# Gate and up projections with tokens in the rows in every block, their product turned by DMA transposes of 16-bit planes

**Profiler page.** One profiled execution on the slowest core, in us unless ns is written; L12 is line 12 of the kernel. 1 busy time (PEld: TensorE's weight loads), 2 busy tenths in 40 slices (PEclk: granted clock), 3 DMA queues, 4 the chain that ended last, 5 costly groups with the idle time before them and its releaser, 6 DMA issues.

```text
span 414.5 us, 6151 instructions
## 1 busy us (share of the span) xinstructions
PE 406.9 (98%) x2192; PEld 332.8 (80%) x2192; DVE 279.5 (67%) x504; ACT 244.3 (59%) x433; POOL 33.1 (8%) x72
## 2 busy tenths in 40 slices
PE   8999999999999999999999999999999999999994
PEld 4788788877777777778888888888888888888883
DVE  3863965877766789837759766777777777545434
ACT  5663973578767757644558864665555665545422
POOL 3120020021222112210000000000000000000000
PEclk9999999999999999999999999999999999999998
DMA  8999993637445323458565358366655556666002
GB/s 288 393 338 364 378 353 108 202 101 242 165 119 188 101 103 124 172 177 291 158 189 172 108 156 285 103 203 202 202 181 168 173 189 202 202 202 201 3 0 101
DMA packets 52401, 78.83 MB, mean 190 GB/s; under 512 B 2076, under 2 KB 29256, under 8 KB 52376
## 3 DMA queue, kind: packets, MB, share of 16 engines
q1 hardware_dynamic: 50472, 73.52, 53.8%
q0 software_dynamic: 1344, 4.43, 3.4%
q10 hardware_dynamic: 560, 0.56, 0.4%
HBM read 77.43 MB, written 1.07 MB: 189 GB/s over the span
## 4 chain that ended last, share of the span: by engine, by line
PE 90%; DMA 7%; DVE 1%; ACT 1%; issue 0%; ACTq 0%; DVEq 0%
PE acc L1616 18%; PE acc L1265 17%; PE acc L1267 16%; PE acc L1266 16%; PE acc L1618 9%; DMA raw<-in_w_in 5%; PE ob L1508 3%; PE sbank L1457 3%; PE ptb L1471 2%; DMA gx<-in_gx 2%; PE acc L1579 1%; PE acc L1580 1%; PE acc L1585 1%; DVE wl L856 1%; PE acc L1306 1%; PE acc L1310 0%
## 5 line engine op out<-in xcount | busy, mean ns | idle before, releaser
L522 ACT ACTIVATE wh<-raw 128x1024 fp32r<-128x1024 f32 (+1 forms) x126 | 130.3, 1045 | 49.1 <-PE acc L1267 30.9
L856 DVE TENSOR_TENSOR wl<-raw,wh 128x1024 fp32r<-128x1024 f32 (+1 forms) x86 | 102.1, 1199 | 49.1 <-ACT wh L522 48.9
L1616 PE MATMUL acc<-xlh,wh 128*128 128x512 f32 x320 | 113.3, 399 | 0.0
L1618 PE MATMUL acc<-xlh,wl 128*128 128x256 f32 x320 | 89.9, 281 | 0.0
L1265 PE MATMUL acc<-wh,xlh 128*128 128x512 f32 (+1 forms) x192 | 76.4, 398 | 0.5 <-DVE wl L856 0.5
L1267 PE MATMUL acc<-wh,xlh 128*128 128x512 f32 (+1 forms) x192 | 73.6, 383 | 0.0
L1266 PE MATMUL acc<-wl,xlh 128*128 128x512 f32 (+1 forms) x192 | 73.4, 382 | 0.0
L1616 PEld LDWEIGHTS acc<-xlh,wh 128*128 128x128 f32 x320 | 60.1, 188 | 14.9
L1618 PEld LDWEIGHTS acc<-xlh,wl 128*128 128x128 f32 x320 | 60.5, 189 | 0.0
L854 DVE TENSOR_TENSOR wl<-raw,wh 128x1024 fp32r<-128x1024 f32 x40 | 48.6, 1221 | 9.2 <-ACT wh L522 9.2
L1265 PEld LDWEIGHTS acc<-wh,xlh 128*128 128x128 f32 x192 | 36.1, 188 | 10.1 <-issue 4.0
(11 more groups left out here) (211 smaller groups left out, 505.9 us busy)
## 6 DMA issues: line engine op xcount, KB each, us to landing
raw<-in_w_in SPq DMA_DIRECT2D x18, 1024.0 KB
raw<-in_w_ffn_gate SPq DMA_DIRECT2D x22, 512.0 KB
raw<-in_w_ffn_up SPq DMA_DIRECT2D x22, 512.0 KB
raw<-in_w_ffn_down SPq DMA_DIRECT2D x22, 512.0 KB
raw<-in_w_mix_out SPq DMA_DIRECT2D x4, 1024.0 KB
raw<-in_w_mem_kv SPq DMA_DIRECT2D x2, 1024.0 KB
raw<-in_w_nsa_o SPq DMA_DIRECT2D x2, 1024.0 KB
raw<-in_w_in SPq DMA_DIRECT2D x3, 512.0 KB, 7.2
```

The lines of the kernel that those rows point to most:

```text
L522: nc.scalar.activation(dst, src if features else src[:, :, 0:w], ACT.Copy).then_inc(hi_done, 1)
L856: nc.vector.tensor_tensor(wl[:, k, :, 0:w], src[:, :, 0:w], wh[:, k, :, 0:w].bitcast(F32), ALU.subtract).then_inc(lo_done, 1)
L1616: nc.tensor.matmul(acc[:, 1 - c, gu], h[:, kk, gu], xlh[:, k].rearrange("p h n -> p (h n)"), start=(k == 0), stop=False)
L1618: ins = nc.tensor.matmul(acc[:, 1 - c, gu, SEQ:2 * SEQ], l[:, kk, gu], xh[:, k], start=False, stop=(k == KD - 1))
```

**Starting point.**

| | before |
|---|---|
| time, median of 3 runs | 416.06 us (415.95 to 416.11) |
| span of the profiled execution | 414.5 us |
| TensorE busy | 406.9 us (98%) |
| VectorE busy | 279.5 us (67%) |
| ScalarE busy | 244.3 us (59%) |
| GpSimd busy | 33.1 us (8%) |
| mean granted TensorE clock | 0.997 |
| DMA, sync queue's share of 16 engines | 53.8% |

**Task.**

```python
def reference(x, mem, ...):
    for l in range(DEPTH):          # DEPTH = 1, BATCH = 1, SEQ = 256, D_MODEL = 1024, D_FF = 2816
        h = rms_norm(x, pre_mix_g[l])
        mem_n = rms_norm(mem, mem_norm_g[l])
        y = hybrid_mixer(h, mem_n, rel_bias, ...)
        x = x + rms_norm(y, post_mix_g[l])
        h = rms_norm(x, pre_ffn_g[l])
        f = (jax.nn.silu(h @ w_ffn_gate[l]) * (h @ w_ffn_up[l])) @ w_ffn_down[l]
        x = x + rms_norm(f, post_ffn_g[l])
    return x
```

**Modification.** All 11 blocks have tokens in the rows of their result, with `xh` and `xl` as stationary factors and products of 512 columns, as in the other projections. ScalarE applies Silu with the row statistic as its scale, and VectorE multiplies, both straight from PSUM. GpSimd copies the float32 product into two planes of 16 bits (`planes`), one DMA transpose on the sync queue turns both planes into `crossed`, and two GpSimd copies interleave them again into `at`, in float32. ScalarE and VectorE split `at` into `ah` and `al`, two blocks later. The transpose of block i stands in the sync queue behind the first half of the load of block i + 4, and behind loads of the down projection for the last four. The loop of the sync queue is unrolled. `planes`, `crossed` and `at` lie where `oh` and `ol` were.

```diff
@@ -124,18 +126,7 @@
 
 def unit_of(v):
 
-    w = v - V_GU
-    if 4 <= w < 4 * GU_BLOCKS:
-        return U_GU + w // 4 * 2 + w % 2, w % 4 // 2
     return v // 2, v % 2
-
-
-def is_features(v):
-    return 4 <= v - V_GU < 4 * GU_BLOCKS
-
-
-def holds_features(u):
-    return not isinstance(u, int) or U_GU + 2 <= u < U_DOWN
 
...
@@ -203,8 +194,13 @@
         gates = sb("gates", [P, TILES, 3 * D])
         with ExitStack() as s:
             w1 = sb("w1", [P, 2, PAIRS, CMP_HID], F32, s)
-        oh = sb("oh", [P, 8, SEQ], F32R)
-        ol = sb("ol", [P, 8, SEQ], F32R)
+        with ExitStack() as s:
+            oh = sb("oh", [P, 8, SEQ], F32R, s)
+            ol = sb("ol", [P, 8, SEQ], F32R, s)
+        planes = sb("planes", [P, 2, TILES, GU_W], U16)
+        crossed = sb("crossed", [P, 2, TILES, GU_W // P, P], U16)
+        at = sb("at", [P, 2, GU_W // P, SEQ])
+        sb("above_at", [P, 2048])
         late = ExitStack()
...
-            def free_slot(u, half):
+            def free_slot(u):
                 if isinstance(u, int) and u < RAW:
                     return
                 d = u - RAW
-                freed_at = 4 * d + 4 if isinstance(d, int) and d < 2 else 2 * d + (7 if holds_features(d) and half == 0 else 6)
-                sp.wait_ge(lo_done, freed_at)
+                sp.wait_ge(lo_done, 4 * d + 4 if isinstance(d, int) and d < 2 else 2 * d + 2 + IN_PIECES)
 
             def unit(u, slot, parts):
-                free_slot(u, slot % 2)
+                free_slot(u)
                 for dst, src in parts:
                     sp.dma_start(dst, src).then_inc(loaded[slot], 32 // len(parts))
 
@@ -430,19 +416,26 @@
                     plain(u, w_mix, 4 * half, SLICE * n)
                     u += 1
 
-            def gate_up(i, j):
+            def gate_up(i, j, between=None):
 
                 for half in range(2):
                     u, slot = U_GU + 2 * i + half, (2 * j + half) % RAW
                     unit(u, slot, [(raw[:, slot, :, GU_W * c:GU_W * c + GU_W],
-                                    w[:, 4 * half:4 * half + 4, bass.ds(i * GU_W, GU_W)])
+                                    w[:, 4 * half:4 * half + 4, GU_W * i:GU_W * i + GU_W])
                                    for c, w in enumerate((w_gate, w_up))])
-
-            for i in range(3):
-                gate_up(i, i % 2)
-            with nc.sync.Fori(0, (GU_BLOCKS - 3) // 2) as it:
-                for j in range(2):
-                    gate_up(it * 2 + (3 + j), 1 - j)
+                    if half == 0 and between is not None:
+                        cross(between)
+
+            def cross(i):
+
+                sp.wait_ge(planes_done, i + 1)
+                if i:
+                    sp.wait_ge(at_done, i)
+                sp.dma_start_transpose(crossed[:].rearrange("p h t f n -> p (h t f) n"),
+                                       planes[:].rearrange("p h t n -> p (h t n)")).then_inc(crossed_d, 16)
+
+            for i in range(GU_BLOCKS):
+                gate_up(i, i % 2, None if i < 4 else i - 4)
             for j in range(2 * KF // 4):
                 u = U_DOWN + j
                 cut = []
@@ -450,6 +443,8 @@
                     n, k = divmod(4 * j + c, KF)
                     cut.append((raw[:, u % RAW, c:c + 2, :], w_down[:, k:k + 2, SLICE * n:SLICE * n + SLICE]))
                 unit(u, u % RAW, cut)
+                if j % 2 == 0 and j < 8:
+                    cross(GU_BLOCKS - 4 + j // 2)
 
             for t in range(TILES):
                 for n in range(2):
...
@@ -502,6 +497,23 @@
                 pool.wait_ge(ev[t], B_MIX + 2)
             nc.gpsimd.dma_start(gpost[:], bass.AP(a["post_ffn_g"].tensor, 0, [[0, P], [1, D]])).then_inc(gpostd, 16)
 
+            def turn_block(i, j):
+
+                pool.wait_ge(prod_done, 2 * i + 2)
+                if i:
+                    pool.wait_ge(crossed_d, 16 * i)
+                nc.gpsimd.tensor_copy(planes[:], act_tok.bitcast(U16).rearrange("p t (n h) -> p h t n", h=2)).then_inc(planes_done, 1)
+                pool.wait_ge(crossed_d, 16 * i + 16)
+                if i > 1:
+                    pool.wait_ge(al_done, i - 1)
+                for h in range(2):
+                    ins = nc.gpsimd.tensor_copy(at[:, j].bitcast(U16).rearrange("p f (t n h) -> p h t f n", t=TILES, h=2)[:, h],
+                                                crossed[:, h])
+                ins.then_inc(at_done, 1)
+
+            for i in range(GU_BLOCKS):
+                turn_block(i, i % 2)
+
 
...
@@ -761,77 +771,51 @@
                 block, w = divmod(FFN_AHEAD + s, 4)
                 parity = (j + block) % 2
                 v = V_GU + FFN_AHEAD + s + 4 * i
-                hi(v, w % FFN_SUBS, 2 * parity + w % 2, w // 2, SLICE, (U_GU // RAW + 1) * 32 + (i + (block - parity)) * 16, v - FFN_SUBS, True)
-
-            def silu_tokens():
+                hi(v, w, 2 * parity + w // 2, w % 2, SLICE, (U_GU // RAW + 1) * 32 + (i + (block - parity)) * 16, v - FFN_SUBS)
+
+            def silu_of(i, j):
 
                 for t in range(TILES):
                     if t == 0:
-                        act.wait_ge(acc0_done, B_GU + 1)
+                        act.wait_ge(acc0_done, i + (B_GU + 1))
                     else:
-                        act.wait_ge(mm_done, V_GU + 4)
-                    nc.scalar.activation(silu[:, t], acc[:, B_GU % 2, t, 0:GU_W], ACT.Silu,
+                        act.wait_ge(mm_done, i * 4 + (V_GU + 4))
+                    if not isinstance(i, int) or i:
+                        act.wait_ge(prod_done, 2 * i + (t - 1))
+                    nc.scalar.activation(silu[:, t], acc[:, j, t, 0:GU_W], ACT.Silu,
                                          scale=rstd[:, 3, t:t + 1]).then_inc(silu_done, 1)
 
-            def ah_turned():
-
-                act.wait_ge(at_done, 1)
-                nc.scalar.activation(ah[:, 0:2, :], ptb[:], ACT.Copy).then_inc(ah_done, 1)
-
-            def second_halves(i, c):
-
-                act.wait_ge(mm_done, i * 4 + (V_GU + 2 * c + 2))
-                if not isinstance(i, int) or i > 1:
-                    act.wait_ge(al_done, 2 * i + (c - 2))
-                nc.scalar.activation(glu[:, c], acc[:, 1 - c, :, SEQ:2 * SEQ], ACT.Copy).then_inc(copy_done, 1)
-
-            def silu_features(i, c):
-
-                act.wait_ge(gate_done, 2 * i + (c - 1))
-                nc.scalar.activation(silu[:, c], silu[:, c], ACT.Silu).then_inc(silu_done, 1)
-
-            def ah_features(i, c):
-
-                act.wait_ge(prod_done, 2 * i + (c + 1))
-                nc.scalar.activation(ah[:, bass.ds(i * 2 + c, 1), :], act_tok[:, c:c + 1], ACT.Copy).then_inc(ah_done, 1)
+            def ah_of(i, j):
+
+                act.wait_ge(at_done, i + 1)
+                nc.scalar.activation(ah[:, bass.ds(i * 2, 2), :], at[:, j], ACT.Copy).then_inc(ah_done, 1)
 
             def ffn_act(i, j, parts=None):
 
+                silu_of(i - 1, 1 - j)
                 for s in range(4):
-                    block, c = (i - 1, 1) if s < 2 else (i, 0)
-                    if s % 2 == 0:
-                        second_halves(block, c)
                     if parts is None:
                         ffn_hi(i, j, s)
                     elif s < len(parts):
                         hi_to(parts[s])
-                    (silu_features, ah_features)[s % 2](block, c)
+                    if s == 2 and (not isinstance(i, int) or i >= 2):
+                        ah_of(i - 2, j)
 
             act.wait_ge(rstd_done, 5)
-            silu_tokens()
-            hi_to(FFN_PARTS[0][1])
-            act.wait_ge(rowr_pe, 1)
-            nc.scalar.activation(rowr[:], sbank[:, 0, 0:SEQ], ACT.Copy).then_inc(rowr_done, 1)
-            ah_turned()
-            second_halves(1, 0)
-            hi_to(FFN_PARTS[0][2])
-            silu_features(1, 0)
-            hi_to(FFN_PARTS[0][3])
-            ah_features(1, 0)
-            ffn_act(2, 0, FFN_PARTS[1])
+            for i in range(1, 3):
+                ffn_act(i, i % 2, FFN_PARTS[i - 1])
             with nc.scalar.Fori(0, (GU_BLOCKS - 5) // 2) as it:
                 for j in range(2):
                     ffn_act(it * 2 + (3 + j), 1 - j)
             split[0] = V_GU + 4 * (GU_BLOCKS - 2) + FFN_AHEAD
             for i in (GU_BLOCKS - 2, GU_BLOCKS - 1):
                 ffn_act(i, i % 2, [split[0] + s for s in range(4)])
-            second_halves(GU_BLOCKS - 1, 1)
-            hi_to(V_DOWN + FFN_AHEAD)
-            silu_features(GU_BLOCKS - 1, 1)
-            hi_to(V_DOWN + 1 + FFN_AHEAD)
-            ah_features(GU_BLOCKS - 1, 1)
+            silu_of(GU_BLOCKS - 1, (GU_BLOCKS - 1) % 2)
+            nc.scalar.preload_act_table(ACT.Sqrt)
             hi_to(V_DOWN + 2 + FFN_AHEAD)
-            nc.scalar.preload_act_table(ACT.Sqrt)
+            ah_of(GU_BLOCKS - 2, (GU_BLOCKS - 2) % 2)
+            hi_to(V_DOWN + 6 + FFN_AHEAD)
+            ah_of(GU_BLOCKS - 1, (GU_BLOCKS - 1) % 2)
             for n in range(2):
```

(160 more changed lines are left out.)

**Effect.** Change in run time: -1.2%.

The new kernel takes 411.33 us (411.26 to 411.44), the old one beside it 416.09 us; the ratio is 0.9879, 95% interval 0.9861 to 0.9897. That is faster by 4.76 us.

A forecast was written before the change was run, and what follows sets the result against it. The prediction took TensorE to bound the kernel where the change acts; 4.2 us from wider products and about 0.65 us from six transposes gave 416.06 - 4.9 = 411.2 us, with 411.3 us likeliest and a range of 410 to 427 us.

The forecast's parts named there:

- TensorE bounds this part: Feed-forward: TensorE is busy in every slice at full granted clock, so its pace sets the end unless a new wait starves it.
- fewer and wider products on TensorE: Ten turned blocks: 48 products of 512 columns replace 32 pairs of 512 and 256, saving 0.4 us a block, 4.2 us.
- Six transposes less on TensorE: Six small transposes on TensorE go, saving about 0.65 us, judged by four that the chain times at 0.44 us.
- Relief of VectorE and ScalarE buys nothing: VectorE and ScalarE lose sums, second halves and gate scaling, but neither was the limit; no saving counted.
- The round of the turned product fits in a block: Per block, GpSimd copies of 3.8 us and a transpose taken as a 2.1 us store: 5.9 us within 10.9 us.
- The last turned product hides behind the down projection: At the end, the last block's turned product is needed only ten down-projection steps of 2.7 us after the block.
- The way to slower: Strided GpSimd copies or a transpose holding the weight queue pace ten blocks at 12 us or more: about 425 us; slower 0.38.
- the row of strided copies that the forecast feared: GpSimd's bias table copies: 212 ns more for 64 more elements, 1 us fixed; 9.8 us for the round's three copies.

**Why the prediction was right, and the one term it mis-sized.**

The forecast was 411.3 us, with 410 to 427 us as the range, and the kernel took 411.33 us. The gain comes from TensorE: its ten blocks need 480 products of 512 columns at 0.227 us each, where they had 320 pairs of 512 and 256 columns at 0.353 us and six transposes, and they last 108.8 us instead of 113.7 us. The old kernel took 416.41 us beside the runs told below, and 416.31 us beside the two with three and five DMA transposes a block.

**TensorE bounds this part.** Right. It is busy in every slice of the feed-forward part before and after, at full granted clock (2.4 GHz). It waits for nothing there in either kernel. With GpSimd's copies and the DMA transposes left out altogether, and zeros in place of the turned product, the kernel takes 411.45 us, the same within the noise.

**Main cause: fewer and wider products on TensorE.** Forecast: 48 products of 512 columns at 0.227 us instead of 32 pairs of 512 and 256 columns at 0.353 us, 0.4 us a block, 4.2 us in ten blocks. The columns streamed are equal, 24,576 a block; the pair takes 0.353 us where one and a half wide products take 0.340 us. Measured: the ten blocks went from 113.7 us to 108.8 us. With the low-weight product cut in two again in the new layout, and nothing else changed, the kernel takes 415.70 us, the ten blocks 113.0 us and a pair again 0.3535 us. So it is the number and width of the products, not which operand is stationary. Sixteen products more a block cost 0.42 us, which is an estimate of 26 ns for each. Every product comes with a load of its stationary factor, so the runs do not tell the cost of one more product from that of one more load, or from that of alternating widths. The Trainium skill ("TensorE: Matmul & The Clock Gate", the section "Wait — 56ns, not 53.3ns?") says that a warm matmul pays about 2.5 ns on top of its columns, seen on another type. The direction agrees: at equal columns, fewer products are cheaper. The size here is larger: 512 columns at 2.4 GHz are 213.3 ns, and the step is 226.7 ns.

**Six transposes less on TensorE.** Forecast 0.65 us, and right: the kernel before spends 0.44 and 0.22 us on them, and with the old widths in the new layout, but without the six, the ten blocks took 113.0 us for 113.7 us. With four transposes per block put on TensorE instead of the way over GpSimd and DMA, the kernel takes 417.29 us. They cost 0.47 us a block and one wait of 0.8 us, more than the whole gain.

**Relief of VectorE and ScalarE buys nothing.** Right: they have 14.8 and 10.6 us less work, while TensorE's own products and transposes account for the 4.9 us.

**The round of the turned product fits in a block.** The round is the product's whole way back: planes, DMA transpose, copies. Right in its outcome; here a term was mis-sized. The forecast had 3.8 us of copies, and 2.1 us for the transpose by a plain store of the same 256 KB: 5.9 us. The copies took 3.5 us (1.04 and 2.42). The transpose took 5.5 us from issue to landing, more than twice the forecast, so the round needs about 8.8 to 9 us of the 10.9 us, and the room was 2 us and not 5. Part of those 5.5 us is likely the load of 1 MB issued just ahead of it in the same queue: with two, three and five transposes a block the last one, which has other transposes just ahead of it, landed 4.6, 3.2 and 3.3 us after its issue (medians). Even that is over 2.1 us. The Trainium skill ("Advanced Engine Details and Errata", "X-Bar Transpose (TRN2)") says that transpose DMAs here are as fast as regular ones. By the time of the DMA engines the trace does not quite agree. The sync queue's packets took 54.6% of 409.5 us of all 16 engines without transposes, 58.3% of 409.6 us with one a block and 63.1% of 409.5 us with two. Over 11 blocks that is 1.4 us for the first transpose and 1.8 us for the second, of 0.26 MB each, where the loads without them (73.5 MB) pay 0.80 us for as much. The loads read from HBM and the transposes from SBUF; no run here makes a plain copy within SBUF, which would be the like for like.

**The last turned product hides behind the down projection.** Right: GpSimd's last copies end at 361.5 us, and the step of the down projection that needs them starts ten steps of 2.72 us after 344.0 us, at 371.2 us.

**The way to slower.** Forecast: rounds of 12 us or more, and about 425 us. It did not happen with one transpose. With two and with three per block the kernel still takes 411.40 and 411.41 us; with five the rounds are 12.7 us and it takes 428.43 us. By an estimate from these, ten rounds that outgrow a block of 10.9 us by 1.8 us each, it would be 429 us. GpSimd's copies of 16-bit elements were nowhere near the row of strided copies that the forecast feared: 1,024 elements take 1.04 us alone, not 4.4.

**What to carry to other kernels.**

On a stage that TensorE bounds with no gap, count its instructions as well as its columns: at equal columns, 48 products of 512 columns took 0.42 us a block less than 32 of 512 and 32 of 256. The gain lasts only if what the new layout needs, here a turn of the product, goes to engines with room: the same turn on TensorE cost 5.84 us, where the new layout gained 4.76 us. Before trusting such a side path, compare its whole round with the time of a block, and test the room by repeating its costliest step: the DMA transpose could be made three times for nothing, and not five times.

**What was not expected of the hardware.**

GpSimd's copies and VectorE's low parts (the remainders `wl` of the weights) slow each other when they meet. In the kernel after, from 303 to 310 us, VectorE:

```profile
304.45 1.50 DVE L836 TENSOR_TENSOR wl<-raw,wh 128x1024 fp32r<-128x1024 f32 x1 [0.47 <-ACT wh L532]
307.17 1.44 DVE L836 TENSOR_TENSOR wl<-raw,wh 128x1024 fp32r<-128x1024 f32 x1 [1.22 <-ACT wh L532]
309.89 1.23 DVE L836 TENSOR_TENSOR wl<-raw,wh 128x1024 fp32r<-128x1024 f32 x1 [1.28 <-ACT wh L532]
```

and GpSimd's two copies that began at 304.17 us, the first undisturbed, the second behind VectorE's (duration ns min/median/max):

```profile
L510 POOL COPY at<-crossed x2: 765/1253/1741, 304.2 to 304.8; 128x512 uint16<-128x512 uint16 x2
```

The low part at 307.17 us began inside GpSimd's copy into the planes (306.49 to 307.53 us) and took 1.44 us instead of 1.23. The Trainium skill ("SBUF — State Buffer", "SBUF: two separate sides") says that a VectorE operation with two SBUF inputs and a GpSimd one take turns on one pair of ports, each holding it for its whole instruction; the trace agrees in the main. GpSimd's second copy took 0.98 us longer than the first, and VectorE had about 1.1 us left when it began. VectorE's two operations were late by less than what was left to GpSimd: by 0.27 us for 0.49, and by 0.21 us for 0.36. From 230 to 408 us the low parts took 1,321 ns in the mean, and 1,225 ns with no GpSimd work in this part at all. That kernel took 411.45 us, so this cost nothing.
